# A hybrid encoder block on eight cores: four serial head stages rebuilt so that projections, gates and the pool branch run between the steps of the recurrence

### What does this kernel compute?

```python
h = rms_norm(x, norm_pre_g)
proj = h @ w_in                                    # 1024 -> 9232 columns
u_a, z_a, q, k, v, o, z_b, gates, g_a, g_b = split(proj)
pooled = multiscale_pool(u_a)                      # 4 channel groups, windows 2/4/8/16, mean minus token
mixed = per_group(pooled @ pool_mix_w)             # 4 groups of 256 x 256
y_a = mixed * pool_scale * silu(z_a)
q, k = split(silu(conv5(concat(q, k)) + conv_b))   # depthwise over time, width 5
hb = mlstm(q, k, v, gates) + flip(mlstm(flipped))  # 4 heads of 256, chunks of 128, two directions
hb = per_head_rms(hb) * mlstm_norm_g
y_b = hb * sigmoid(o) * silu(z_b)
merged = sigmoid(g_a + b0) * (y_a @ w_pp) + sigmoid(g_b + b1) * (y_b @ w_pm)
out = x + rms_norm(merged @ w_out, norm_post_g)
```

### Which lines change?

Nearly the whole body is rewritten. The next head's q and k projections and convolutions, the present head's v projection, token-major k and scores of the next tile pair, and the previous head's output gates and transposes are cut into units, and the loop of 16 recurrence steps takes some units between the matmuls of each step. In the last head's second half the units are those of the pool branch. Other parts: the scores of a tile are computed once and masked for both directions; the gate factor scales v instead of k, and a running maximum is kept; the decayed state is one 257-column tile per half, with the denominator as its last column; the convolution's bias matmul is gone (the bias goes into the activation), and SiLU is one `Silu` activation where Tanh stays in the output gate and the merge. The pool mix is multiplied into the u columns of the input projection on the chip in the first sequence; the pool matmuls take 8 columns at tile edges instead of 128. Weights are cast by DMAs from DRAM to DRAM on GpSimd's queue, 58 pieces of up to 128 x 2048 elements: 8 before the first tile, the others 2 or 1 per step of the first sequence. The next sequence's x tiles are normalised and transposed between the output tiles of the present one.

```diff
-        for c in range(8):
-            up_item((win_d, c, 7168, 16, blocks_dest(B_GATE, 1, 0, 1, c, 16), srcn(1), gpre(c), None, None))
...
-                for ci in range(4):
-                    for g in range(NG):
-                        mm(pb, [(wh[:, ci, c, :], xT[:, c, g * 512:(g + 1) * 512]) for c in range(8)])
-                        cp("act", qkpre[:, ci, 2 + g * 512:2 + (g + 1) * 512], pb)
...
-                        pairs = [(diag[:, ci * 5 + j], qkpre[:, ci, g * 512 + j:g * 512 + j + 512]) for j in range(5)]
-                        pairs.append((rowb[0:1, cg * 128:(cg + 1) * 128], rowb[0:1, 2048:2560]))
...
+        def cast_piece(name, j, a, b):
+            def go():
+                dma("pool", b_d[name][j][:, a:b], w_d[name][j][:, a:b], [], [("w", name, j, a // 2048)])
+            casts.append(go)
...
+            def conv(j, g):
+                def go():
+                    pb = psv(bank())
+                    mm(pb, [(diag[kind][:, j * 5 + k], qkpre[:, j, g * 512 + k:g * 512 + k + 512]) for k in range(5)])
+                    act(dst[:, j, g * 512:(g + 1) * 512], pb, AF.Silu, bias=parc(P_CB + cg))
...
+            def u_g(n, t):
+                def go():
+                    pb = psv(FB())
+                    mm(pb, [(xT[:, c, t * 128:(t + 1) * 128], woz[:, c, :]) for c in range(8)])
+                    act(th_[n], pb[:, 0:256], AF.Tanh, scale=0.5)
+                    act(sl_[n], pb[:, 256:512], AF.Silu)
+                    stt(a_, th_[n], 1.0, sl_[n], ALU.add, ALU.mult)
+                    stt(yb[base + n], hfirst[:, t], rsh[:, t:t + 1], a_, ALU.mult, ALU.mult)
...
+        def scan_num(h, i):
+            for dr in range(2):
+                pairs = [(Sm[:, t, dr], vp[:, t, dr, 0:257])]
+                if i > 0:
+                    pairs += [(qT[h % 2][:, c, t * 128:(t + 1) * 128], Cb[:, dr, c, 0:257]) for c in range(2)]
+                mm(numv[dr][:, 0:257], pairs)
...
+        def scan_p(h, i, dr):
+            for dc in range(2):
+                mm(Pv[:, dc], [(ktok[:, t, dc * 128:(dc + 1) * 128], vp[:, t, dr, 0:257])])
+                stt(Cst[:, dr], Cst[:, dr], g_dd[:, dr, h, i:i + 1], Pv, ALU.mult, ALU.add)
+            if dr == 0:
+                act(Cb[:, dr, :, 0:257], Cst[:, dr], AF.Identity, scale=dn)
+            else:
+                ts("dve", Cb[:, dr, :, 0:257], Cst[:, dr], dn, None, ALU.mult)
...
+                    seq.append((tl * 128, 8, utok[(t - 1) % 6][:, os_], poolE[:, pgp * 2], False, t == NT - 1))
...
+        for t in range(0, NT, 2):
+            x_pair(0, t, BK4, True)
+        for sq in range(NSEQ):
+            run_list(qu[:8]); gates(GB2, sq); run_list(qu[8:]); run_list(ku)
+            for h in range(NH):
+                for i in range(NT):
+                    if sq == 0:
+                        docast(2 if i % 2 == 0 else 1)
+                    scan_num(h, i)
+                    if pu:
+                        pu[0](); pu[1]()
+                    if not pu and qs:
+                        qs.pop(0)()
+                    scan_evac(h, i)
+                    scan_p(h, i, 0)
+                    if pu:
+                        pu[2]()
+                    run_list(fi[:2])
+                    scan_p(h, i, 1)
+                    if pu:
+                        pu[3]()
+                    run_list(fi[2:])
+                    run_list(qs)
+            for i in range(HALF):
+                run_list(fin_step(NH - 1, i))
+            for g in range(NG):
+                run_list([p3_unit(g, oc) for oc in range(8)])
+                for tl in range(4):
+                    out_unit(sq, g, tl)()
+                    run_list(c1[tl * n // 4:(tl + 1) * n // 4])
+                    if nxt and tl % 2 == 1:
+                        x_pair(sq + 1, g * 4 + tl - 1, BK4, True)
```

More of the change, by code:

```diff
@@ L17 @@
 BLK = 256
+SCRATCH = 4096
 class V:
@@ L41, in __getitem__ @@
                 b = n if i.stop is None else i.stop
+                st = 1 if i.step is None else i.step
                 assert 0 <= a < b <= n, (a, b, n)
@@ L60, in blocks @@
                 o = s.off + sum(i * t for i, t in zip(idxs, st[:-1]))
-                for b in range(o // BLK, (o + run - 1) // BLK + 1):
+                for b in range(o // blk, (o + run - 1) // blk + 1):
                     res.add((s.space, b))
@@ L114, in add @@
             if w is not None:
-                s._dep(op, w, "raw")
+                s._dep(op, w)
+            if k[0] == "ps":
+                for r in s.rd.get(k, ()):
+                    if r.eng != eng:
+                        s._dep(op, r)
         for k in wk:
@@ L260, in build, with __init__, alloc @@
                  "act": [es.enter_context(nc.semaphore("d_act%d" % i)) for i in range(6)],
-                 "pool": [es.enter_context(nc.semaphore("d_pool%d" % i)) for i in range(6)]}
+                 "pool": [es.enter_context(nc.semaphore("d_pool%d" % i)) for i in range(16)]}
         block = es.enter_context(nc.Block())
         class Arena:
-            def __init__(s): s.top = 0
-            def alloc(s, shape, ty=F32, at=None):
+            def __init__(s): s.top = 0; s.high = 0
+            def alloc(s, shape, ty=F32):
@@ new lines, in build @@
+        vp = A.alloc([NT, 2, 258], BF16)
+        ktok = A.alloc([NT, 256], BF16)
+        Sm = A.alloc([NT, 2, 128], BF16)
+        hfirst = A.alloc([NT, 256])
+        Cst = A.alloc([2, 2, 257])
+        Cb = A.alloc([2, 2, 258], BF16)
+        woz = A.alloc([8, 512], BF16)
+        th_ = [A.alloc([256]) for _ in range(2)]
+        sl_ = [A.alloc([256]) for _ in range(2)]
+        a_ = A.alloc([256])
+        yb = [A.alloc([256], BF16) for _ in range(4)]
+        junk = [A.alloc([256], BF16) for _ in range(2)]
@@ new lines, in build @@
+        qT = [None, None]
+        qT[1] = A.alloc([2, S], BF16)
+        LIVE = A.top
+        qT[0] = A.alloc([2, S], BF16)
+        kT = A.alloc([2, S], BF16)
+        qkpre = A.alloc([2, S + 4], BF16)
+        wqk = [A.alloc([2, 8, 128], BF16) for _ in range(2)]
+        wv = A.alloc([8, 256], BF16)
+        diag = [A.alloc([10, 128], BF16) for _ in range(2)]
+        mix = A.alloc([8, 256], BF16); utb = [A.alloc([8, 128], BF16) for _ in range(2)]
+        wub = [A.alloc([1024], BF16) for _ in range(2)]
@@ new lines, in build @@
+        BTOP = A.top
+        A.top = PH
+        gsb = A.alloc([2, NT, 8])
+        lfn = A.alloc([2, NT, 4]); gaa = A.alloc([2, NT, 4]); gbn = A.alloc([2, NT, 4])
+        dg = A.alloc([2, 128]); d0 = A.alloc([128]); d1 = A.alloc([128]); mrun = A.alloc([128])
+        gcol = A.alloc([2]); wgt = A.alloc([8, 16], BF16)
+        assert A.top <= LIVE
+        A.top = LIVE
+        wu = A.alloc([8, 1024], BF16)
+        utok = [A.alloc([1024], BF16) for _ in range(6)]
+        wza = [A.alloc([8, 128], BF16) for _ in range(2)]
@@ new lines, in build @@
+        yaT = A.alloc([8, 512], BF16)
+        sz = [A.alloc([512]) for _ in range(2)]
+        C1TOP = A.top
+        A.top = PH
+        w3 = [A.alloc([4, 8, 128], BF16) for _ in range(2)]
+        wout = A.alloc([8, 1024], BF16)
+        mgT = A.alloc([8, 512], BF16)
+        tA = [A.alloc([512]) for _ in range(2)]
+        tB = [A.alloc([512]) for _ in range(2)]
+        xre = [A.alloc([1024]) for _ in range(2)]
+        xn = [A.alloc([1024], BF16) for _ in range(2)]
+        yo = [A.alloc([1024]) for _ in range(2)]
@@ new lines, in build, with xload @@
+        xs = [A.alloc([1024]) for _ in range(2)]
+        assert A.top <= LIVE, (A.top, LIVE)
+        A.top = C1TOP
+        xs += [A.alloc([1024]) for _ in range(2)]
+        A.top = max(A.top, BTOP)
+        mgv = lambda c: mgh[:, c:c + 1]
+        parc = lambda o: par[:, o:o + 1]
+        gpost = par[:, P_GPOST:P_GPOST + 1024]
+        gpre = par[:, P_GPRE:P_GPRE + 1024]
+        def xload(sq, t):
+            dma("sp", xs[t % 4].ap, x_d[sq, t * 128:(t + 1) * 128, :], [], [xs[t % 4]])
+        cd = cst_d.rearrange("p (a b) -> p a b", b=128)
@@ new lines, in build @@
+        dma("sp", par.ap, par_d, [], [par])
+        for k in range(4):
+            xload(0, k)
+        dma("pool", identb.ap, cd[:, C_ID], [], [identb])
+        for c_, v_ in ((C_ID, identf), (C_MF, maskF), (C_MB, maskB), (C_ONE, onesf), (C_PERM, perm), (C_SHIFT, shift), (C_FIRST, first)):
+            dma("sp", v_.ap, cd[:, c_], [], [v_])
+        casts = []
+        def cast_piece(name, j, a, b):
+            def go():
+                dma("pool", b_d[name][j][:, a:b], w_d[name][j][:, a:b], [], [("w", name, j, a // 2048)])
+            casts.append(go)
@@ new lines, in cast_all, with wkeys @@
+        def cast_all(name, j):
+            n = WSHAPES[name][1]
+            for a in range(0, n, 2048):
+                cast_piece(name, j, a, min(n, a + 2048))
+        def wkeys(name, j, a=0, b=None):
+            n = WSHAPES[name][1] if b is None else b
+            return [("w", name, j, k) for k in range(a // 2048, (n + 2047) // 2048)]
```

(134 more changed lines are left out.)

913 lines of the change are left out of this document (375 added, 538 removed).

### What does the profiler show before the change?

One profiled execution on the slowest core, in us unless ns is written; L12 is line 12 of the kernel. 1 busy time (PEld: TensorE's weight loads), 2 busy tenths in 40 slices (PEclk: granted clock), 3 DMA queues, 4 the chain that ended last, 5 costly groups with the idle time before them and its releaser, 6 DMA issues.

```text
span 2807.4 us, 42508 instructions; the slowest of 8 cores (2762.5 to 2807.4 us)
## 1 busy us (share of the span) xinstructions
PE 2089.0 (74%) x11536; PEld 1064.0 (38%) x11632; DVE 1116.9 (40%) x3017; ACT 1053.4 (38%) x2595; POOL 391.7 (14%) x558
## 2 busy tenths in 40 slices
PE   0288678687668599788792685977859769988986
PEld 0235335335325253333342353443534425433432
DVE  1336536536536412423423146263462622244243
ACT  3335525526515432212114247374473723111121
POOL 0001201201201201221211003020030200122122
PEclk9997688687769699999995797987979879999998
DMA  8244452565564204334434110010100021344343
GB/s 206 97 91 64 80 84 64 124 140 118 128 135 82 68 9 156 120 129 142 137 114 156 38 39 1 1 39 1 39 1 1 2 68 53 121 150 144 127 142 105
DMA packets 221961, 246.81 MB, mean 88 GB/s; under 512 B 117537, under 2 KB 139041, under 8 KB 221601
## 3 DMA queue, kind: packets, MB, share of 16 engines
q1 hardware_dynamic: 205090, 224.65, 29.8%
q0 software_dynamic: 4608, 16.78, 1.5%
q10 hardware_dynamic: 12032, 2.66, 0.4%
HBM read 201.54 MB, written 42.50 MB: 87 GB/s over the span
## 4 chain that ended last, share of the span: by engine, by line
PE 53%; DMA 13%; DVE 12%; issue 9%; ACT 8%; SPq 1%; DVEq 1%; POOL 1%; ACTq 1%; POOLq 0%
PE ps L346 51%; DVE arena L327 6%; ACT arena L309 5%; DMA arena<-w_in 4%; DMA wsc<-arena 4%; ACT arena L331 3%; DMA arena<-wsc 2%; PE ps L351 2%; DVE arena L333 2%; DVE arena L319 2%; DVE arena L312 2%; DMA arena<-x 1%; DVEq L158 1%; POOL arena L312 1%; DMA arena<-w_out 1%
## 5 line engine op out<-in xcount | busy, mean ns | idle before, releaser
L346 PE MATMUL ps<-arena 128*128 128x512 bf16 (+5 forms) x10768 | 2011.2, 341 | 433.2 <-DVE arena L312 132.5
L346 PEld LDWEIGHTS ps<-arena 128*128 128x128 bf16 x10864 | 1000.9, 103 | 1417.2 <-issue 695.3
L327 DVE SCALAR_TENSOR_TENSOR arena<-arena,ps 128x512 f32<-128x512 f32 (+2 forms) x960 | 485.4, 539 | 874.0 <-PE ps L346 418.9
L312 POOL TENSOR_TENSOR arena<-arena 128x128 bf16<-128x128 bf16 (+3 forms) x480 | 355.3, 752 | 2165.6 <-ACT arena L309 1197.2
L309 ACT ACTIVATE arena<-ps 128x512 f32<-128x512 f32 (+2 forms) x640 | 272.5, 426 | 759.3 <-PE ps L346 663.8
L309 ACT ACTIVATE arena<-ps,arena 128x128 bf16<-128x128 f32 (+2 forms) x640 | 280.4, 470 | 426.3 <-PE ps L346 368.4
L331 ACT CAST arena<-ps 128x512 bf16<-128x512 f32 (+1 forms) x352 | 179.2, 509 | 357.2 <-PE ps L346 308.7
L351 PE MATMUL ps<-arena 128*128 128x128 bf16 x768 | 112.4, 272 | 266.7 <-DVE arena L319 151.5
L319 DVE TENSOR_SCALAR arena<-arena 128x128 bf16<-128x128 f32 (+5 forms) x465 | 167.0, 394 | 266.2 <-DMA arena<-w_in 173.1
L309 ACT ACTIVATE arena<-arena 128x256 bf16<-128x256 bf16 (+4 forms) x462 | 217.3, 501 | 76.5 <-DVE arena L319 23.5
L327 DVE SCALAR_TENSOR_TENSOR arena<-arena 128x1 f32<-128x1 f32 (+3 forms) x540 | 184.0, 346 | 137.6 <-ACT arena L309 75.7
(11 more groups left out here) (16 smaller groups left out, 124.0 us busy)
## 6 DMA issues: line engine op xcount, KB each, us to landing
arena<-wsc SPq DMA_DIRECT2D x64, 1024.0 KB, 5.8
arena<-x SPq DMA_DIRECT2D x64, 512.0 KB, 7.1
arena<-w_in SPq DMA_DIRECT2D x160, 128.0 KB, 3.5
arena<-wsc SPq DMA_DIRECT2D x8, 2560.0 KB, 11.0
arena<-w_in SPq DMA_DIRECT2D x64, 256.0 KB, 3.7
arena<-wsc SPq DMA_DIRECT2D x64, 256.0 KB, 3.0
y<-arena POOLq DMA_DIRECT2D x32, 512.0 KB, 5.8
wsc<-arena SPq DMA_DIRECT2D x112, 128.0 KB, 2.5
```

The source lines that it names most:

```text
L312: sc.add(eng, lambda e: e.tensor_tensor(out.ap, a.ap, b.ap, op), reads=[a, b], writes=[out])
L327: sc.add(eng, lambda e: e.scalar_tensor_tensor(out.ap, a.ap, sa, bap, op0, op1), reads=r, writes=[out])
L346: ins = e.matmul(out.ap, l.ap, rh.ap, start=(i == 0), stop=(i == n - 1))
```

### How long did it take before?

| | before |
|---|---|
| time, median of 3 runs (lowest to highest) | 2789.33 us (2786.19 to 2800.51) |
| profiled execution, span of the slowest core | 2807.4 us |
| span of the eight cores | 2762.5 to 2807.4 us |
| PE (TensorE matmul) busy | 2089.0 us, 74% |
| VectorE (DVE) busy | 1116.9 us, 40% |
| ScalarE (ACT) busy | 1053.4 us, 38% |
| GpSimd (POOL) busy | 391.7 us, 14% |
| chain that ended last | PE 53%, DMA 13%, DVE 12%, issue 9%, ACT 8% |
| bytes moved by DMA | 246.81 MB |

### What did the forecast say?

TensorE was taken to bound the kernel, loosely in the heads. Two sequences at 2010 us, the start at 95, the second start at some 25 and 70 for casting DMAs gave 2200 us, range 2060 to 2400.

### What happened to the run time?

Run time went down by 13.0%.

The changed kernel takes 2430.51 us (median of 4 runs, lowest 2427.16) against 2787.76 us of the kernel before on the same chip: ratio 0.870, 95% interval 0.867 to 0.873. That is 357 us, or 13%, faster; the forecast was 2200 us with 2060 to 2400 as its range, so the gain is real and about 230 us smaller than forecast. One run of the changed kernel took 2562.2 us, with one die's four cores at a granted clock of 0.86 where the others had 0.94; such slow runs are left out of this and of every other ratio here. The profiled execution spans 2425.6 us (before: 2807.4).

A forecast was written before the change was run, and what follows sets the result against it.

The forecast's parts named there:

- The first step of the forecast: Recurrence in the heads: the change fills its waits with other matmuls, claimed more important than the matmul cut of about 5%.
- the second reason of the forecast: Conv-bias and mix matmuls, half of the scores and most of the pool's edge work go: about 5% of matmul work.
- the forecast's own counts: 512-column matmuls per sequence: heads about 2110, last stage 1950 before; first q projection to last gate about 2170, then 1675 after.
- 430 us for that stage: Last stage of a sequence after the change: 1675 matmuls of 512 columns at 0.255 us each, 430 us.
- the price of the interleaved stretch: First q projection to last gate, per sequence: about 2170 matmuls at 0.265 us, 575 us, thin filling not covering VectorE's chain.
- the second start: Start of the second sequence: its 108 us shrink to some 25 us inside the first sequence's last stage.
- The start: Kernel start: 95 instead of 150 us, as no cast through SBUF precedes x.
- The allowance of 70 us for the casts: First sequence: casting DMAs share GpSimd's queue with small copies that the recurrence needs; 70 us allowed.
- The case of 256 table loads: Output gates: mixing Tanh and Silu needs four loads per step, 328 us of ScalarE, partly hidden; chance one in three.

### Why was the forecast right on the direction and too low by 230 us?

**The main cause of the gain: other heads' matmuls run inside the recurrence.** Before, a head (the second of the second sequence) was 16 recurrence steps of 3.2 to 3.8 us, with TensorE busy for 31 of 51 us, beside 125 us of projections, gates and transposes: 177 us from head to head. After, that work lies between the steps and a head takes 131 us. With the interleave alone undone, all other parts of the change kept, the kernel took 3117 us against 2430.5: a head took 233 us, in its 90 us of steps TensorE was busy for 37 us at a granted clock of 0.50 (the lower level, 1.2 GHz). Before, the clock in such a stretch was 0.83; in the changed kernel's steps it is 1.00. The first step of the forecast, that the waits of the recurrence are what the change fills, is thus right. The 687 us are not all overlap won over the kernel before: the new step is also longer by itself (5.6 to 6.5 us unfilled), which adds about 290 us over the eight heads, and only the filling hides that. Taken off, an estimate of 2830 us is left for the change without interleave, no less than the 2788 us before; it is rough, as that kernel also takes 144 us from the last step of a head to the next one's first where the kernel before took 124.

**Fewer matmuls, the second reason of the forecast, can't carry the gain alone** (nor can the casts by DMA): without the interleave they leave the kernel 12% slower than before. They have their share of it, which no run measures by itself. By the forecast's own counts the two sequences lose 430 matmuls of 512 columns, an estimate of 100 us at the 0.23 us that one keeps TensorE busy. TensorE's busy time fell by 274 us in all and its idle time by 108, but the busy time also fell with the higher clock in the steps. The last stage fell by 90 us in the second sequence, part of it work that moved into the heads. The forecast had 430 us for that stage, it took 408.

**First step that failed: the price of the interleaved stretch, from the first q projection to the last gate.** It was taken as 0.265 us per matmul of 512 columns, 575 us per sequence; the second sequence's took 660 us, or 0.30. That is 85 us per sequence, 170 in all. At 0.23 us of busy time per matmul the price left TensorE 76 us of idle time per sequence; it was idle for 145. The first 8 steps of a middle head are full (TensorE busy for 72 of 76 us); in the next 7, which get only two units each, it was busy for 30 of 44. There the serial chain of a step (numerator, VectorE's evacuations and two state updates, copies) sets the time: a step takes 6.5 us with nothing in it, 6.3 with two units and 6.4 with three. The forecast named this chain by its VectorE operations, which in such a step take about 3 us; the rest of the 6.3 us, waits between the engines above all, it priced too low. Two runs bear on it: a third unit put into each thin step cost the steps next to nothing (44.5 us for seven against 43.9) and saved about 20 us in all; state tiles set apart, so that one direction's update no longer waits 1.33 us for the copy of the other's, shortened a thin step from 6.3 to 5.5 us and saved 38 us.

The two don't add up to 170 us, nor could the thin steps alone: they hold only 42 of the 145 idle us. The last head, which has no next head's projections to take in, holds 39, and the stretches before the first step and behind the last one hold 41, at granted clocks of 0.91 and 0.82. The forecast priced neither apart, and no run changes them; what they are worth stays open.

**Second step that failed: the second start was to shrink to 25 us inside the last stage.** It shrank by nothing: 108 us went, and the first sequence's last stage, which took it in, is 114 us longer than the second sequence's (522 against 408). The forecast put nothing down for waits there, and two in-order waits make up more than half of the 114 us. TensorE stood for 75.8 us before transposes whose x was not normalised yet, and its clock fell after these waits (0.88 over the stage, against 0.98); and x loads that waited for VectorE stood ahead of the weights in one DMA queue. Normalising earlier alone saved only 20 us, as the wait went over to the weights (TensorE's waits for them rose from 45 to 90 us); with the x loads issued later as well, 75 us came back. Some 50 us of the stage's 114 remain, explained only in part; the transposes themselves, 16 us of TensorE's time, are among them.

**The smaller terms.** The start was forecast at 95 us and took 115: eight pairs of x tiles, one after the other, with TensorE's transposes waiting for VectorE for 98 us. The allowance of 70 us for the casts was about the size (61 us between the sequences' heads), by luck, as the way was not the one given, casts ahead of small copies on GpSimd's queue: 42 us of it are two waits of TensorE for the transposed u columns of the mix fold. The load behind the longer one took 30.5 us to land, where 3.6 is the median, with ten casts under way and the DMA engines busy for 0.92 of the time; that the casts delayed it is read from the trace, not shown by a run. The case of 256 table loads, given one chance in three, fell: 5 loads in all. The terms add up: 20 + 170 - 9 + 89 - 44 = 226 us between 2200 and 2426.

### What carries over to other kernels?

The steps of this recurrence have a chain that the filling doesn't shorten, so look at the thinnest step, not at the average: there the time is the chain, waits between engines included, and a third unit moved into it cost next to nothing. Then add up the engine's idle time by stretch before choosing what to mend: the thin steps held 42 of 145 us, and the last head on the one hand and the two ends of the stage on the other, which have no neighbouring head's work to take in, held about as much each. Work that is moved "inside" another stage on in-order engines and queues costs what its first wait costs: here it came back only when both its long chain and its loads were moved. Start its long chain a stage ahead, and issue its loads when their buffers have long been free, or the wait only changes its name. And where a scheduler finds conflicts by blocks, give tiles that run side by side blocks of their own.

### What did the runs show of the hardware?

Three small VectorE operations late in the first sequence's last stage took 1.41, 2.10 and 2.33 us, where such an operation usually takes about 0.16 us, and each ended within 0.03 us of a GpSimd addition that had begun before it. The longest, GpSimd and VectorE of the changed kernel:

```profile
1348.43 2.33 POOL L369 TENSOR_TENSOR arena<-arena 128x1024 f32<-128x1024 f32 x1 [3.28 <-DVE arena L378]
...
1348.46 2.33 DVE L411 TENSOR_SCALAR arena<-arena 128x2 int32<-128x2 int32 x1
1350.90 0.16 DVE L383 SCALAR_TENSOR_TENSOR arena<-arena 128x2 f32<-128x2 f32 x1
```

An operation on two elements took 2.33 us beside a GpSimd addition of 2.33 us that began 0.03 us before it, where the next took 0.16 us. The Trainium skill's page "SBUF — State Buffer", section "SBUF: two separate sides", says that GpSimd and a VectorE operation that has two SBUF inputs or runs in a two-port mode take turns at a shared pair of ports, held for a whole instruction. These rows agree with it in time; no row shows in which mode the operation ran.

TensorE's clock after such a wait, in the changed kernel: the row of the timeline, then busy time by engine and granted clock (the number behind the five engines) in 4 us that begin 2.3 us after its start.

```profile
1328.69 1.01 PE L408 MATMUL ps<-arena 128*128 128x128 bf16 x8 [15.98 <-DVE arena L383]
```

```profile
1331.00:1335.00 4.00, 3.88 (x10) 1.46 (x10) 0.69 (x1) 0.53 (x2) 0.00 (x0) 0.55 0.09 34
```

After 15.98 us idle the granted clock was 0.55 in these 4 us, with TensorE busy for 3.88 of them: this wait cost its own length and then some matmuls near the lower level of 1.2 GHz.
